# The first block's mixer as one stream: three panels first, five panels as ten fills between the attention's heads

**Trace summary.** The page is one execution under the profiler, slowest core; times in us unless marked ns, Lnnn a source line. Parts: engine busy times, 40 slices in busy tenths (PEclk is TensorE's granted clock), DMA queues, the critical chain, the costliest instruction groups (busy, mean ns, idle before and its releaser), DMA issues.

```text
span 4091.1 us, 65068 instructions
## 1 busy us (share of the span) xinstructions
PE 3827.3 (94%) x25613; PEld 3194.5 (78%) x25613; DVE 2177.4 (53%) x3518; ACT 1402.8 (34%) x1956; POOL 1478.4 (36%) x503
## 2 busy tenths in 40 slices
PE   6999989999999997899999998998999899989997
PEld 5888867888888886788886676876878888878785
DVE  6444766444644385856535445677665534433332
ACT  3322343322422233232234443242425433435231
POOL 1343322443344332234431002243447743334431
PEclk9999989999999998899999999898999999989998
DMA  5444424444444341444321001243344432212221
GB/s 179 154 152 135 150 57 134 140 150 138 152 137 156 103 125 46 130 137 150 108 76 22 13 23 63 83 128 105 126 134 144 153 107 59 77 53 89 87 90 53
DMA packets 560079, 441.64 MB, mean 108 GB/s; under 512 B 60396, under 2 KB 558077, under 8 KB 559613
## 3 DMA queue, kind: packets, MB, share of 16 engines
q1 hardware_dynamic: 559869, 438.67, 34.7%
HBM read 431.58 MB, written 2.83 MB: 106 GB/s over the span
## 4 chain that ended last, share of the span: by engine, by line
PE 66%; DVE 14%; issue 11%; ACT 4%; POOL 2%; DMA 1%; SPq 1%; DVEq 0%; ACTq 0%; POOLq 0%
PE ps_all L2199 19%; PE ps_all L2201 18%; PE ps_all L2200 18%; DVE acc L2875 4%; DMA g_raw<-in_w_mod_dram 1%; PE ps_all L1940 1%; PE ps_all L2184 1%; PE ps_all L1960 1%; ACT w_hi L1375 1%; PE ps_all L2034 1%; PE ps_all L2179 1%; DVE prod_t L2985 1%; DVE gate_t L2724 1%; PE ps_all L2180 1%; ACT prod_t L1501 1%
## 5 line engine op out<-in xcount | busy, mean ns | idle before, releaser
L872 POOL TENSOR_TENSOR w_lo<-raw,w_hi 128x2048 fp32r<-128x2048 f32 (+4 forms) x284 | 1187.1, 4181 | 2265.4 <-ACT w_hi L1375 2164.1
L2199 PE MATMUL ps_all<-h_hi,w_hi 128*128 128x512 f32 (+1 forms) x2704 | 1065.5, 394 | 22.7 <-ACT gate_t L1496 10.4
L2201 PE MATMUL ps_all<-h_hi,w_lo 128*128 128x512 f32 (+1 forms) x2704 | 1050.8, 389 | 0.0
L2200 PE MATMUL ps_all<-h_lo,w_hi 128*128 128x512 f32 (+1 forms) x2704 | 1050.4, 388 | 0.0
L1375 ACT ACTIVATE w_hi<-raw 128x2048 fp32r<-128x2048 f32 (+4 forms) x278 | 472.6, 1701 | 1443.6 <-PE ps_all L2201 1301.1
L2199 PEld LDWEIGHTS ps_all<-h_hi,w_hi 128*128 128x128 f32 x2704 | 518.3, 192 | 130.2 <-issue 12.9
L2875 DVE SCALAR_TENSOR_TENSOR acc<-g_raw,c_col,acc 128x256 f32<-128x256 f32 x1104 | 618.2, 628 | 1.7
L2201 PEld LDWEIGHTS ps_all<-h_hi,w_lo 128*128 128x128 f32 x2704 | 517.2, 191 | 104.5
L2200 PEld LDWEIGHTS ps_all<-h_lo,w_hi 128*128 128x128 f32 x2704 | 518.3, 192 | 100.5 <-issue 1.0
L2199 PE MATMUL ps_all<-hid_hi,w_hi 128*128 128x512 f32 (+1 forms) x1272 | 482.2, 379 | 22.1 <-DVE hid_lo L2988 13.7
L2201 PE MATMUL ps_all<-hid_hi,w_lo 128*128 128x512 f32 (+1 forms) x1272 | 474.1, 373 | 0.0
(11 more groups left out here) (407 smaller groups left out, 5341.1 us busy)
## 6 DMA issues: line engine op xcount, KB each, us to landing
raw<-in_w_ffn_gu_dram SPq DMA_DIRECT2D x88, 1024.0 KB, 5.0
g_raw<-in_w_mod_dram SPq DMA_DIRECT2D x72, 1024.0 KB, 5.0
raw<-in_ffn_w_in_dram SPq DMA_DIRECT2D x66, 1024.0 KB, 5.0
g_raw<-in_ada_w_dram SPq DMA_DIRECT2D x48, 1024.0 KB, 5.3
raw<-in_w_ffn_down_dram SPq DMA_DIRECT2D x32, 768.0 KB, 4.9
raw<-in_w_ffn_down_dram SPq DMA_DIRECT2D x32, 640.0 KB, 4.4
raw<-in_ffn_w_out_dram SPq DMA_DIRECT2D x24, 768.0 KB, 4.9
raw<-in_ffn_w_out_dram SPq DMA_DIRECT2D x24, 640.0 KB, 4.4
```

Of the source, the lines that this page charges most:

```text
L872: nc.gpsimd.tensor_tensor(v(w_lo), v(raw), v(w_hi).bitcast(F32), ALU.subtract).then_inc(sem["w_split_lo"], 1)
L2199: nc.tensor.matmul(o, whi, mhi, start=first, stop=False)
L2200: nc.tensor.matmul(o, whi, mlo, start=False, stop=False)
L2201: return nc.tensor.matmul(o, wlo, mhi, start=False, stop=last)
```

**Starting point.**

| what | us |
|---|---|
| median of 3 runs | 4094.75 (4091.03 to 4096.25) |
| the profiled execution, its time / its span | 4092.89 / 4091.1 |
| TensorE matmul busy | 3827.3 (94%) |
| VectorE (DVE) busy | 2177.4 (53%) |
| ScalarE (ACT) busy | 1402.8 (34%) |
| GpSimd (POOL) busy | 1478.4 (36%) |
| mean granted clock of TensorE | 0.966 |

**Reference program.**

```python
def hybrid_mixer(h, w_in, w_out, sinks, ...):        # h: 1 x 512 x 1024, f32
    proj = h @ w_in                                   # 1024 x 2048
    q, k, v, lx, lg, sb, sc, sx = jnp.split(proj, offs, axis=-1)
                                                      # widths 512, 128, 128, then 256 each
    y_attn = sliding_window_attention(q, k, v, sinks) # 8 heads of 64, 2 KV heads, window 128, ALiBi, sinks
    lx = causal_depthwise_conv(lx, lru_conv_w, lru_conv_b)
    y_lru = jax.nn.gelu(lg) * rg_lru(lx, ...)         # two sigmoid gates, then a scan over 512 tokens
    y_sc = sb * causal_depthwise_conv(sc * sx, sc_conv_w)
    y = jnp.concatenate([y_attn, y_lru, y_sc], axis=-1)
    return y @ w_out                                  # 1024 x 1024

def first_block(x, c, ...):
    for l in range(2):                                # DEPTH = 2
        mod = (silu(c) @ w_mod[l] + b_mod[l]) ...     # 1024 x 9216, one row
        x = x + 0.5 * mod[2] * swiglu(modulate(x, g, mod[0], mod[1]), ...)
        x = x + mod[5] * hybrid_mixer(modulate(x, g, mod[3], mod[4]), ...)
        x = x + 0.5 * mod[8] * swiglu(modulate(x, g, mod[6], mod[7]), ...)
    return rmsnorm(x, g_final)
```

**Patch.** The panels come in the order recurrence input, keys with values, queries 0, queries 1, and then the short convolution's three and the gate. The first three panels run as before, a panel at a time. The other five are cut into ten fills of 128 columns (24 matmuls each), which TensorE runs between the heads by the table `MIX_FILLS`, into two banks that the panels before used; ScalarE takes each fill out by itself. The scores of all heads now use one pair of banks instead of two in turn. The one-row products 2 to 5, the scan of the recurrence and the short convolution stand on DVE between the heads. Four diagonals are made by one instruction instead of four, two of the scale-and-add instructions of a head are one, and the maximum with the sink and its negation are one. The high and low parts of the mixer's output are all written after the last head, in the order `MIX_ORDER`, and the split of one weight panel of the following step comes after them. The diff, cut to its core:

```diff
...
+MIX_PANELS = ("lx", "kv", "q0", "q1", "sc", "sx", "sb", "lg")
+MIX_FILLS = ((0,), (1,), (2, 3), (4,), (5, 6), (7,), (8,), (9,))
+MIX_ORDER = (0, 1, 6, 7, 2, 4, 5, 3)
...
-    starts = [768, 1024, 1536, 1792, 1280, 512]
+    starts = {"lx": 768, "kv": 512, "sc": 1536, "sx": 1792, "sb": 1280, "lg": 1024}
-        if j < 6:
-            return [(None, wp[:, :, starts[j]:starts[j] + 2 * P])]
+        name = MIX_PANELS[j]
+        if name in starts:
+            return [(None, wp[:, :, starts[name]:starts[name] + 2 * P])]
...
-                totals=dict(in_evac=8, lconv=2, gates_mm=2, gates_r=2, gates_i=2, lru_t=1, lru_m=1, lru_q=1, lru_h=1,
+                totals=dict(in_evac=13, mix_fill=5, lconv=2, gates_mm=2, gates_r=2, gates_i=2, lru_t=1, lru_m=1, lru_q=1, lru_a=1, lru_s=1,
...
-    diags = sb("diags", [P, 2, 4, P], at=tmp + 8192)
+    diags = sb("diags", [P, 2, 4, P], at=g_raw_at + 8192)
...
+    def mixed(k):
+        return mq[:, k, :] if k < 4 else lt[:, k - 4, :] if k < 6 else sxt[:, k - 6, :]
...
-                for j in range(6):
+                for j in range(7):
                     split_lo(ahead(st, 0, j, True))
-                order = [(4, lt[:, 0, :]), (5, lt[:, 1, :]), (6, sxt[:, 0, :]), (7, sxt[:, 1, :])] + [(i, mq[:, i, :]) for i in range(4)]
-                for j in (6, 7):
-                    split_lo(ahead(st, 0, j, True))
-                for n, (k, full) in enumerate(order):
-                    h_low(b, n, k, S, full, (h_hi, h_lo))
+                for n, k in enumerate(MIX_ORDER):
+                    h_low(b, n, k, S, mixed(k), (h_hi, h_lo))
+                split_lo(ahead(st, 0, 7, True))
...
+        def fill_out(f):
+            j, c = 3 + f // 2, f % 2
+            if c:
+                act.wait_ge(sem["panel_used"], st["p0"] + j + 1)
+            else:
+                act.wait_ge(sem["mix_fill"], b["mix_fill"] + f // 2 + 1)
+            nc.scalar.activation(dest[MIX_PANELS[j]][:, c, :], ps_all[:, 2 + f % 2, :], ACT.Copy).then_inc(sem["in_evac"], 1)
+            if c and j < 7:
+                split_hi(ahead(st, 0, j, True))
...
+        def keep(i):
+            act.wait_ge(sem["at_o"], b["at_o"] + 2 * i + 2)
+            nc.scalar.activation(mq[:, i, :], ps_s[:, :], ACT.Copy).then_inc(sem["y_at"], 1)
+        def high(n):
+            k = MIX_ORDER[n]
+            if k < 4:
+                act.wait_ge(sem["y_at"], b["y_at"] + k + 1)
+            else:
+                name = "y_lru" if k < 6 else "y_sc"
+                act.wait_ge(sem[name], b[name] + 1)
+            nc.scalar.activation(h_hi[:, k * S:(k + 1) * S], mixed(k), ACT.Copy).then_inc(sem["h_hi"], 1)
+        act.wait_ge(sem["lam_in"], b["lam_in"] + 1)
+        nc.scalar.activation(sm(14, 2), sm(17, 2), ACT.Exp).then_inc(sem["lam_exp"], 1)
+        evac(0)
+        evac(1)
+        gate(0, ga, "gate_a_b", "gates_r")
+        act.wait_ge(sem["lru_q"], b["lru_q"] + 1)
+        act.wait_ge(sem["gates_r"], b["gates_r"] + 2)
+        for c in range(2):
+            ins = nc.scalar.activation(lt[:, c, :], ga[:, c, :], ACT.Tanh, scale=lsp[:, c:c + 1])
+        ins.then_inc(sem["lru_t"], 1)
+        evac(2)
+        gate(1, gx, "gate_x_b", "gates_i")
+        act.wait_ge(sem["lru_t"], b["lru_t"] + 1)
+        for c in range(2):
+            ins = nc.scalar.activation(ga[:, c, :], ga[:, c, :], ACT.Exp, scale=lsp[:, 4 + c:5 + c])
+        ins.then_inc(sem["lru_a"], 1)
+        act.wait_ge(sem["lru_m"], b["lru_m"] + 1)
+        nc.scalar.activation(lt[:, :, :], lt[:, :, :], ACT.Sqrt, scale=2.0).then_inc(sem["lru_s"], 1)
+        for u in range(NQ):
+            exps(u)
+            if u >= 3 and u % 2:
+                keep(u // 2 - 1)
+            for f in MIX_FILLS[u]:
+                fill_out(f)
+            if u == NQ - 1:
+                act.wait_ge(sem["in_evac"], b["in_evac"] + 13)
+                nc.scalar.activation(lg[:, :, :], lg[:, :, :], ACT.Gelu_apprx_tanh).then_inc(sem["gelu"], 1)
+            first_copy(u)
+        for n in range(7):
+            high(n)
+        keep(3)
+        high(7)
+        split_hi(ahead(st, 0, 7, True))
...
+        def fill(f):
+            j, c = 3 + f // 2, f % 2
+            if f >= 2:
+                pe.wait_ge(sem["in_evac"], b["in_evac"] + f + 2)
+            rows_of(ps_all[:, 2 + f % 2, :], j, c).then_inc(sem["panel_used" if c else "mix_fill"], 1)
...
-            if h >= 2:
-                pe.wait_ge(sem["at_s_read"], b["at_s_read"] + h - 1)
+            if h == 0:
+                pe.wait_ge(sem["in_evac"], b["in_evac"] + 3)
+            else:
+                pe.wait_ge(sem["at_s_read"], b["at_s_read"] + h)
+            if h == 4:
+                pe.wait_ge(sem["in_evac"], b["in_evac"] + 5)
...
+        weights(0)
+        first_panel(st, [ps_g[:, c, :] for c in range(2)]).then_inc(sem["panel_used"], 1)
+        rows_of(ps_u[:, 0, :], 1, 0)
+        tokens_of(ps_u[:, 1, :], 1, 1).then_inc(sem["panel_used"], 1)
+        gates(0)
+        reduce_gemv(gemvs[0])
+        pe.wait_ge(sem["in_evac"], b["in_evac"] + 1)
+        rows_of(ps_g[:, 0, :], 2, 0)
+        rows_of(ps_g[:, 1, :], 2, 1).then_inc(sem["panel_used"], 1)
+        gates(1)
+        reduce_gemv(gemvs[1])
         scores(0)
-        for h in range(NQ):
-            if h + 1 < NQ:
-                scores(h + 1)
-            if h >= 1:
-                values(h - 1)
-            weigh(h)
-            if h == 2:
-                for n in range(5, len(st["gemvs"])):
-                    reduce_gemv(st["gemvs"][n])
+        pe.wait_ge(sem["gates_i"], b["gates_i"] + 2)
+        for u in range(NQ):
+            for f in MIX_FILLS[u]:
+                fill(f)
+            if u in (1, 3, 4, 6) and (1, 3, 4, 6).index(u) + 2 < len(gemvs):
+                reduce_gemv(gemvs[(1, 3, 4, 6).index(u) + 2])
+            if u + 1 < NQ:
+                scores(u + 1)
+            turn(u)
+            if u:
+                values(u - 1)
         values(NQ - 1)
...
-        mix_gemv(2)
...
-        mix_gemv(4)
-        dve.wait_ge(sem["gates_i"], b["gates_i"] + 2)
-        ch.link(V.tensor_tensor(gx[:, :, :], gx[:, :, :], cx[:, :, :], ALU.mult))
...
-            ch.step(V.scalar_tensor_tensor(att[:, q, 0, P:2 * P], pair[:, 0, P:2 * P], HD ** -0.5, alibi[:, head, P:2 * P], ALU.mult, ALU.add))
-            ch.step(V.scalar_tensor_tensor(att[:, q, 1, :], pair[:, 0, 2 * P:4 * P], HD ** -0.5, alibi[:, head, :], ALU.mult, ALU.add))
-            for n in (2, 3):
-                last = V.scalar_tensor_tensor(att[:, q, n, :], pair[:, 1, (n - 2) * 2 * P:(n - 1) * 2 * P], HD ** -0.5, alibi[:, head, :], ALU.mult, ALU.add)
-                if n == 2:
-                    ch.step(last)
-            last.then_inc(sem["at_s_read"], 1)
+            ch.step(V.scalar_tensor_tensor(att[:, q, 0, P:2 * P], ps_g[:, 0, P:2 * P], HD ** -0.5, alibi[:, head, P:2 * P], ALU.mult, ALU.add))
+            ch.step(V.scalar_tensor_tensor(att[:, q, 1, :], ps_g[:, 0, 2 * P:4 * P], HD ** -0.5, alibi[:, head, :], ALU.mult, ALU.add))
+            V.scalar_tensor_tensor(att[:, q, 2:4, :], ps_g[:, 1, :].rearrange("p (n k) -> p n k", k=2 * P), HD ** -0.5, heads(alibi[:, head, :], 2),
+                                   ALU.mult, ALU.add).then_inc(sem["at_s_read"], 1)
             dve.wait_ge(sem["at_s_read"], b["at_s_read"] + h + 1)
             ch.link(V.tensor_reduce(mx, att[:, q, :, :], AX_X, ALU.max))
-            ch.link(V.tensor_scalar(mx, mx, sinks_col(h), None, ALU.max))
-            V.tensor_scalar(nm, mx, -1.0, None, ALU.mult).then_inc(sem["at_max"], 1)
+            V.tensor_scalar(nm, mx, sinks_col(h), -1.0, ALU.max, ALU.mult).then_inc(sem["at_max"], 1)
...
-            for n in range(4):
-                ins = V.tensor_scalar(diags[:, q, n, :], ident[:, :], su[:, n:n + 1], None, ALU.mult)
-            ins.then_inc(sem["at_p"], 1)
+            V.tensor_tensor(diags[:, q, :, :], ident.rearrange("p (o q) -> p o q", o=1).broadcast_to([P, 4, P]),
+                            su.rearrange("p (n o) -> p n o", o=1).broadcast_to([P, 4, P]), ALU.mult).then_inc(sem["at_p"], 1)
...
+        dve.wait_ge(sem["gates_i"], b["gates_i"] + 2)
+        ch.link(V.tensor_tensor(gx[:, :, :], gx[:, :, :], cx[:, :, :], ALU.mult))
+        for u in range(NQ):
+            share(u)
+            if u == 0:
+                mix_gemv(2)
+            elif u == 1:
+                dve.wait_ge(sem["lru_s"], b["lru_s"] + 1)
+                dve.wait_ge(sem["lru_a"], b["lru_a"] + 1)
+                ch.link(V.memset(lt[:, :, 0:1], 1.0))
+                ch.link(V.tensor_tensor(gx[:, :, :], gx[:, :, :], lt[:, :, :], ALU.mult))
+                for c in range(2):
+                    ch.link(V.tensor_tensor_scan(lx[:, c, :], ga[:, c, :], gx[:, c, :], 0.0, ALU.mult, ALU.add))
+            elif u == 2:
+                mix_gemv(3)
+            elif u == 3:
+                mix_gemv(4)
+            elif u == 5:
+                dve.wait_ge(sem["in_evac"], b["in_evac"] + 9)
```

(92 more changed lines are left out.)

26 lines of the change are left out of this document (7 added, 19 removed).

**Outcome.** New time over old: 0.9970, so close to no change.

| kernel | median us | runs | ratio to the kernel before, 95% interval |
|---|---|---|---|
| before | 4092.97 | 10 | |
| after | 4080.36 (4075.80 to 4086.37) | 10 | 0.9970 (0.9961 to 0.9980) |

The change gives 12.6 us, 0.3%.

A forecast was written before the change was run, and what follows sets the result against it. It took TensorE, idle some 26 us a layer in the heads, as the bound, with DVE as rival. About 16 us a layer less 3 to 4 us behind the heads, two layers times about 13, gave 4068 us, range 4042 to 4094.

The forecast's parts named there:

- heads with the five panels: Merged loop of heads and ten fills: 108 to 114 us, which leaves about 16 us a layer of gain.
- TensorE idle while the heads run, some 26 us a layer: In the heads: TensorE busy 62.21 of 88 us at clock 0.83, so some 26 us a layer are idle.
- A loop of 108 to 114 us: Merged loop: stalls bring DVE to 100 or 110 us, so it lasts 108 to 114 us rather than 100.
- TensorE's need of 97 to 100 us: Merged loop: fills of 55 us plus the heads' own matmuls of about 42 us on TensorE.
- The part ahead of the loop costs what it cost before: Ahead of the merged loop: no cost was stated; only 55 us of panels plus 73 us of heads were compared.
- The weight splits stretch DVE's work: In the loop: GpSimd's weight splits stall DVE five times by 4 us, bringing it to 100 or 110 us.
- A return of 3 to 4 us a layer behind the heads: Behind the last head: late output parts and late weight split return 3 to 4 us a layer as output projection wait.
- The merged DVE instructions are a small part of the sum: DVE in the heads: eight heads at nearly 6 us; no separate gain was stated for merged instructions.
- The strongest way to the other side: In the loop: fills do not overlap the chain, loop 130 us, time about 4104 us; slower by over 0.2% had chance 0.09.

**Why the prediction had the direction right and the size wrong.**

The forecast was 4068 us, a gain of some 26 us. The change gave 12.6 us (4092.97 to 4080.36, ratio 0.9970, interval 0.9961 to 0.9980). That is inside the stated range of 4042 to 4094 us, and just under half of the gain that was forecast.

**Main cause.** The ten fills between the heads do what they are for: in the first layer TensorE is busy 98.19 of 101.40 us while the heads run. With the same fills in two batches of five the kernel took 4109.47 us, 29.1 us more. But nearly half of what the merged loop gives is lost at its two ends.

- In front, TensorE reaches the recurrence's gate products one panel earlier than before and waits there 8.55 us in the first layer, and about 8 us in the second in four profiles of kernels with this front (3.72 us in the new kernel's own). Before, it waited 0.33 us and nothing. With these products half a panel later and the first one-row reduction ahead of them, nothing else changed, the kernel took 4067.81 us, by the ratios about 10 us less.
- Behind the heads, the reduction of the first one-row product waits 5.96 and 9.10 us, where before it was 0.17 and 3.13. With GpSimd's eight low parts cut to 8 of 512 columns each, so that the rest of them is missing from the result, the kernel took 4070.94 us, by the ratios about 8 us less.

The sum, forecast against the profiles, both layers together:

| term | forecast, us | measured, us |
|---|---|---|
| heads with the five panels | +32 | +33.0 |
| ahead of the heads | 0 | -6.3 (first layer), about +3.5 (second, at the usual wait) |
| behind the heads | -6 | -12.2 |
| outside the two mixers | 0 | -5.2 |
| sum | +26 | about +13 |

The measured terms come from one profile of each kernel, with 55 us of the kernel before's panels counted to its heads. For the second layer's front, the four other kernels with the same front stand in. The gain that the forecast had and the kernel has not is missing behind the heads (6 us), outside the mixers (5 us, cause open) and in the first layer's front (6 us, part of it made up in the second).

**Point by point.**

- *TensorE idle while the heads run, some 26 us a layer.* This held: 23.1 us in the first layer and 24.0 us in the second between the first scores and the output projection, of which the new kernel leaves 3.2 and 9.3 us. But only about half of it came from the heads' going round. The rest was one wait of 11.35 us in each layer, for the first head's diagonals, which stood on DVE behind the recurrence's scan. The wait for these diagonals is 2.34 us in the new kernel. This idle time is the reservoir the change draws on, and the heads with the five panels went from 125.4 to 102.9 us in the first layer and from 128.4 to 117.9 in the second: 33 us in all. The forecast had 32 us (16 a layer).
- *A loop of 108 to 114 us.* It took 102.9 and 117.9 us, 110 on average, with neither layer inside the forecast, so the average owes something to luck. TensorE's need of 97 to 100 us was right for the first layer (98.19 us busy); in the second it was 107.05 us, at a granted clock of 0.91. The two layers differ since the second has six one-row products instead of five, and longer ones: DVE is busy 66 us of the loop in the first and 85 in the second. DVE was put at 100 to 110 us for both, which was too much: it does not set the pace in the first layer, and in the second it makes TensorE wait 7.5 us in total at the turns.
- *The part ahead of the loop costs what it cost before.* This is the first step that failed, and it failed silently: the forecast set 55 us of panels plus 73 us of heads against the new loop and put the part ahead at no cost. Before, a whole further panel of some 11 us stood between the recurrence's input and its gate products; now only the keys' and values' panel does. The convolution on DVE ends 19 us after the input's copy begins, in the kernel before (19.2 us) as in the new one (19.0 us), because DVE first walks through a chain of tiny instructions and meets two weight splits. What was covered before now leaves TensorE waiting for 8.55 us. DVE in turn waits 4.59 us for a reduction that was put behind the gate products. In the second layer the new wait of about 8 us is more than made up, in part because the change also took away one of 4.75 us, for a one-row product among the panels, and the low clock behind it (0.54 over 6.9 us). The forecast did not count that either.
- *The weight splits stretch DVE's work.* The mechanism was right, the size and in part the place were wrong. Five stalls of 4 us were charged to the loop, 20 us a layer. DVE's instructions there ran longer than their usual length by some 7 us in the first layer and 12 us in the second, and TensorE for the most part had fills to do meanwhile. In the front the splits cost time directly, where a 0.17 us instruction took 4.54 us and three multiply-adds 6.43 instead of 2.3 us, with TensorE behind them. This agrees with the Trainium skill, SBUF — State Buffer, section "Who interferes with whom": a DVE instruction with two SBUF inputs contends with a GpSimd instruction that reads SBUF, and in the other case, a 2-port mode, whoever issues first holds the shared ports for its whole length. Here the stretched tiny instruction began 0.04 us after the split and ended with it.
- *A return of 3 to 4 us a layer behind the heads.* This is the second step that failed, a term of the sum at half its size. It was 6.2 and 6.0 us, and by another way than the late weight split: TensorE waited for a one-row product, whose fetch waits for all eight low parts and so goes out 8.6 us after the last head instead of 2.8. These low parts stand in one row since the fills read the input's high and low parts until the last head, so the output's, which go to the same place, cannot be written sooner. Issuing the fetch 9.6 us earlier gave nothing (4083.68 us): six multiply-adds then took 12.03 us instead of 2.45, two of them 4.78 and 4.71 us beside one weight split each.
- *The merged DVE instructions are a small part of the sum.* Alone in the kernel before they gave 8.2 us (4084.79 us), and undone in the new kernel they cost 1.1 us (4081.43 us), less than the spread of the runs. The two halves of the change seem to draw on the same idle time; the spread of the runs leaves it short of shown.

**The strongest way to the other side** was a loop of 130 us because fills and chain do not overlap, with 4104 us. It did not happen, but the two batches show that it is near: they took 4109.47 us.

What stays open: the pair of profiles has 22.4 us less in the two mixers up to the first update of x, but 17.2 us less in the span. The 5.2 us between them lie outside: 2.4 us ahead of the first mixer and 4.5 us between the mixers are lost, 1.7 us behind the second is won. The kernel before with the merged DVE instructions alone also lost 1.2 and 3.6 us in the first two of these stretches, so the moved panels are not shown to be the cause, and one profile of each kernel cannot tell it from how executions differ. The remaining 4.6 us down to the medians' 12.6 are what the new kernel's profiled execution was quicker than its median; it had the short wait in the second layer's front (4.4 us less than usual).

**What to carry to other kernels.**

When work is moved out of a stretch to fill gaps elsewhere, ask what that work had been hiding where it stood: here one panel had covered the chain from a copy through DVE to the next small product, and moving it laid a wait of 8 us a layer bare. Then look at what the moved work keeps alive: fills that read a buffer until the end push everything that must overwrite it into one row behind the end. Two cures for the same idle time need not add (8.2 and 11.5 us gave 12.6), so measure each alone before both are put into a sum.

**What the runs showed of the hardware that was not expected.**

- Short instructions suffer most from GpSimd's splits, in proportion: an instruction on 2 columns, 0.17 us elsewhere, took 4.54 us beside a split of 4.56 us. Seven DVE instructions caught by a weight split ended 0.02 to 0.6 us after it, with lengths of 0.17 to 0.75 us of their own: of six multiply-adds of 0.47 us each, the two that met a weight split took 4.78 and 4.71 us.
- Whether DVE meets a split is a matter of a fraction of a microsecond. A multiply-add that began 0.08 us before a weight split took 0.75 us; the same one, begun 0.04 us after the split in another kernel, took 5.00 us. In the kernel before, a scaling that by the profile began 0.04 us before a split (481.48 and 481.52 us) was stretched all the same, to 4.92 us, so the recorded starts do not decide such cases. With the last multiply-add the second layer's front waited 3.72 us in one execution and 8.09 to 8.28 us in four others, with the same order of instructions there.
- The four gate matmuls took 3.78 us after the waits of 8.55, 8.28 and 3.72 us, where the granted clock was 0.50, the lower of its two levels (1.2 GHz). They took 1.98 us after one of 2.98 us, with the clock at 1.00, but 3.57 us after one of 2.19 us, at 0.56; what sets the two apart is open. A wait of TensorE thus can cost more than its own length.
